# Two of the first loads of a decoder step move from SyncE's DMA queue to ScalarE's

## The chip, the cores and the metric

The kernel runs on the 8 cores of one Trainium2 chip. Each core has TensorE (PE in the profile, with its weight loads as PEld), VectorE (DVE), ScalarE (ACT), GpSimd (POOL) and SyncE (SP), and 16 DMA engines that carry what any of these engines issues. SyncE and ScalarE each issue into a DMA queue of their own; the profile calls SyncE's q1 and ScalarE's q10. The metric is the time of one execution on the device, in microseconds, of the slowest core. Every core computes its own share and none waits for another.

## The reference

The reference is one inference step of a decoder layer. All tokens, a prompt of 1024 with 16 meta tokens in front and 8 sequences of 8 new tokens, go through one combined projection, pooling and latent attention, an output projection and a squared-ReLU MLP:

```python
xn = rms_norm(x, g_attn)
u_pool, q_lat, c_kv, k_r, gate_logits = split(xn @ w_in, IN_SPLITS)   # D_MODEL = 1024
c_kv = rms_norm(c_kv, g_kv_lat)                                        # 256 wide
k_r = apply_rope(k_r, cos, sin)                                        # 32 wide
q = rms_norm(q_lat, g_q_lat) @ w_uq                                    # q_lat 384 wide
...
h = x + (g_pool * pool_out + g_att * attn_out) @ w_o
z = relu(rms_norm(h, g_mlp) @ w_ff1)
y = h + (z * z) @ w_ff2
```

What matters here is the beginning: the projection of x onto the key latents and rotary keys (288 columns) and the query latents (384 columns), summed over the 1024 features of x.

## The kernel before, in words

Each core takes 128 of the prompt's tokens and one sequence of new tokens as its own, and needs the key latents of all others too. x lies in DRAM turned, features first: 8 chunks (`KD`) of 128 features, each with `XCOLS` = 1104 token columns. The first stage, called the front here, goes over the chunks k = 0 to 7. In each, TensorE multiplies x's chunk with the chunk of `w_lat` (128 features by 288 + 384 columns) and adds into PSUM.

Four engines work on one chunk. ScalarE rounds x into `xh` (L1145) and the first 288 weight columns into `wh` (L1149) and squares x (L1152). VectorE scales the core's own columns into `xg` (L1505) and forms the remainders `xl` (L1511) and `wl` (L1515). TensorE then runs the query latents (L573, six matmuls) and the own latents (L566 and L567), which need `xg` and the raw weights, and after them the latents of the other 8 token tiles (L560, three matmuls a tile, 24 a chunk), which need `xh`, `xl`, `wh` and `wl`.

The raw data come by DMA into `x_raw`, which holds 4 chunks (`XBUF`), and `w_raw`. Chunk 0 comes in pieces, so that work can begin early: x's columns 0 to `SOON` = 336, `SOON` to `MID` = 720, and `MID` to 1104, and the weights' columns 0 to 288 and 288 to 672. Every later chunk is one transfer of x (552 KB) and one of the weights (336 KB). All loads but two are issued by SyncE, in the order of its program (L380 to L389); ScalarE's program begins with two of its own, the scale columns `cols` (L1135) and the second piece of chunk 0's weights (L1136). After these its program goes on to a table load and its arithmetic.

The semaphore `front_in[k]` counts 16 for each of chunk k's two transfers, so 32 means that both are there; for k = 1 and later ScalarE and VectorE wait for 32 before they touch either. The last piece of chunk 0's x has the semaphore `last_in`. Before chunk 4's x is issued SyncE waits until chunk 0's has been used, since it goes into the same place. Behind the front follow the keys and queries, the cached pages, the attention, the output projection and the MLP, whose weights SyncE streams through a ring of 8 places.

Of the kernel before, what the change touches and what calls it, by code (L numbers as in the profile page):

```python
# [65 lines left out]
XCOLS = OTHER_AT + OTHERS  # L66
# [88 lines left out]
def program(nc, A, Y):  # L155
# [44 lines left out]
    w_raw, x_sq = f_r("w_raw", [P, KD, LAT]), f_r("x_sq", [P, 2, XCOLS])  # L200
# [15 lines left out]
    x_raw = x_r("x_raw", [P, XBUF, XCOLS])  # L216
# [57 lines left out]
    front_in = [sem(f"front_in{k}") for k in range(KD)]  # L274
# [20 lines left out]
    S = {k: sem(k) for k in names}  # L295

    def slot(i):
        return ring[:, i % SLOTS, :]
# [17 lines left out]
    MID = TILES[5][0] + TILES[5][1]  # L316
# [36 lines left out]
    def used(i):  # L353

        if i < T_UKT:
            return S["proj"], i + 1
        if i < T_UV:
            return S["qt_p"], 1
        if i < T_O:
            return S["uv"], H  # L360
        if i < T_FF:
            return S["o"], i - T_O + 1
        f = next(f for f in range(NF) if i in (w1_tile(f), w2_tile(f)))
        return (S["w1"] if i == w1_tile(f) else S["w2"]), f + 1
# [11 lines left out]
    with nc.Block() as block:  # L376

        @block.sync
        def _(sp):
            sp.dma_start(x_raw[:, 0, 0:SOON], A["xT"][:, 0, 0:SOON]).then_inc(front_in[0], 16)  # L380
            sp.dma_start(w_raw[:, 0, 0:KVR], A["w_lat"][:, 0, 0:KVR]).then_inc(S["wq_in"], 16)
            sp.dma_start(x_raw[:, 0, SOON:MID], A["xT"][:, 0, SOON:MID]).then_inc(S["late_in"], 16)
            sp.dma_start(x_raw[:, 0, MID:XCOLS], A["xT"][:, 0, MID:XCOLS]).then_inc(S["last_in"], 16)
            for k in range(1, KD):
                if k >= XBUF:
                    sp.wait_ge(S["sq"], through(k - XBUF))
                    sp.wait_ge(S["xl"], through(k - XBUF))
                sp.dma_start(x_raw[:, k % XBUF, :], A["xT"][:, k, :]).then_inc(front_in[k], 16)
                sp.dma_start(w_raw[:, k, :], A["w_lat"][:, k, :]).then_inc(front_in[k], 16)  # L389
            sp.dma_start(wq[:], A["w_uk"]).then_inc(S["wq_in"], 16)  # L390
            for i in range(NSTREAM):
                if i < XBUF:

                    sp.wait_ge(S["sq"], through(KD - XBUF + i))
                    sp.wait_ge(S["xl"], through(KD - XBUF + i))
                elif i == XBUF:
                    sp.wait_ge(S["lat_p"], NT - 1)
                elif i == SLOTS:
                    sp.dma_start(w_uq[:], A["w_uq"]).then_inc(S["uq_in"], 16)
                elif i == SLOTS + 2:  # L400
                    sp.dma_start(wpm[:], A["w_pool_map"]).then_inc(S["wpm_in"], 16)
                if i >= SLOTS:
                    sp.wait_ge(*used(i - SLOTS))
                if i == T_O + 2:
                    assert [(T_O + n) % SLOTS for n in (2, 3, 4)] == [HIGH_SLOT, HIGH_SLOT + 1, HIGH_SLOT + 2]
                    sp.wait_ge(S["pv"], H // 2)
                sp.dma_start(slot(i), A["stream"][i]).then_inc(ring_in[i % SLOTS], 16)
                if i == T_UKT + 1:

                    sp.wait_ge(S["proj"], T_UKT)  # L410
                    sp.dma_start(kT[QK:ROWS, :, :], A["key_rows"]).then_inc(S["mask_in"], 16)
                    sp.dma_start(qT[QK:ROWS, :, 0:NEW_AT], A["query_rows"]).then_inc(S["mask_in"], 16)
                    sp.wait_ge(S["po"], KD)
                    sp.dma_start(tri_raw[:], A["tri"]).then_inc(S["mask_in"], 16)
                    sp.wait_ge(S["gp"], 1)
                    sp.dma_start(x_own[:], A["xT"][:, :, OWN_AT:OWN_AT + TOK]).then_inc(S["xo_in"], 16)
            for a in range(0, KD, 3):
                b = min(a + 3, KD)
                sp.wait_ge(S["y"], b)
                sp.dma_start(Y["yT"][:, a:b], y_out[:, a:b]).then_inc(S["y_stored"], 16)  # L420
            sp.wait_ge(S["y_stored"], 16 * 3)
            sp.wait_ge(S["stored"], 16 * 4)
# [625 lines left out]
        def _(act):  # L1048
# [85 lines left out]

            act.dma_start(cols[:], A["cols"]).then_inc(S["cols_in"], 16)  # L1135
            act.dma_start(w_raw[:, 0, KVR:LAT], A["w_lat"][:, 0, KVR:LAT]).then_inc(S["w0_in"], 16)  # L1136
            act.wait_ge(S["ident"], 1)
            nc.scalar.activation(rstd_b[:, 0:1], ones[:, 0:1], ACT.Sqrt).then_inc(S["warm"], 1)
            act.wait_ge(S["cols_in"], 16)
# [742 lines left out]
```

## Time and profile before

| what | us |
| --- | --- |
| median of 3 runs | 387.73 (387.67 to 387.81) |
| the profiled execution | 387.86 |
| its span on the slowest core (core 3) | 386.0 |
| spans of all cores | 385.5 to 386.0 |
| PE busy | 375.1 (97%) |
| DVE busy | 173.8 (45%) |
| ACT busy | 138.3 (36%) |

The span runs from the first to the last instruction of the slowest core; the 1.86 us between it and the profiled execution's time lie around the instructions. All times inside the trace are counted from the span's start. Busy shares are averages over a program whose stages have different limits.

### The profile page before, as it was taken

The numbers are of one execution on the slowest core, as the hardware profiler recorded it, in microseconds if no ns is written. First come the engines' busy times: TensorE is split into PE (matmuls) and PEld (weight loads), VectorE is DVE, ScalarE is ACT, GpSimd is POOL, SyncE is SP. The second block draws the span as 40 slices with busy tenths as digits, with TensorE's granted clock in tenths as the row PEclk, the third lists the DMA queues.
The fourth block names the chain that finished last, engine by engine and source line by source line (L and its number), as shares of the span: only waits on it lengthen the run. The fifth ranks groups of instructions, "written<-read, shape, count | busy, mean of one in ns | idle before, by whom it ended". The sixth has DMA issues, their size and how long they took to land.

```text
span 386.0 us, 7451 instructions; the slowest of 8 cores (385.5 to 386.0 us)
## 1 busy us (share of the span) xinstructions
PE 375.1 (97%) x3001; PEld 358.8 (93%) x3001; DVE 173.8 (45%) x426; ACT 138.3 (36%) x312; POOL 42.4 (11%) x78
## 2 busy tenths in 40 slices
PE   5999999999999999999999999999999999999996
PEld 5899999888999999999897987899999999999996
DVE  2577686278454866666576863633000000000002
ACT  4656313257767665563554440112000000000000
POOL 1040125224615000100000000000000000000000
PEclk9999999999999999999999999999999999999999
DMA  7997399996342700000000000899889898998941
GB/s 189 324 258 255 90 285 332 307 302 192 118 109 47 197 0 2 0 2 3 0 2 0 2 2 0 219 317 312 263 267 289 293 282 274 295 281 287 293 149 58
DMA packets 20424, 66.55 MB, mean 172 GB/s; under 512 B 2516, under 2 KB 4740, under 8 KB 20260
## 3 DMA queue, kind: packets, MB, share of 16 engines
q1 hardware_dynamic: 18342, 60.42, 50.5%
q0 software_dynamic: 1760, 5.45, 5.5%
q8 instruction: 24, 0.39, 0.5%
q10 hardware_dynamic: 288, 0.21, 0.2%
q14 instruction: 10, 0.08, 0.1%
HBM read 65.25 MB, written 0.82 MB: 171 GB/s over the span
## 4 chain that ended last, share of the span: by engine, by line
PE 92%; DVE 3%; DMA 2%; issue 1%; SPq 1%; ACT 0%; DVEq 0%; ACTq 0%
PE ps L1024 15%; PE ps L1033 15%; PE ps L677 10%; PE ps L799 7%; PE ps L800 6%; PE ps L560 6%; PE ps L1006 4%; PE ps L624 3%; PE ps L883 2%; PE ps L657 2%; DMA w_raw<-in_w_lat 2%; PE ps L719 2%; PE ps L932 2%; PE ps L826 2%; PE ps L891 2%; PE ps L900 2%
## 5 line engine op out<-in xcount | busy, mean ns | idle before, releaser
L1024 PE MATMUL ps<-hg,ring 128*128 128x136 f32 x512 | 64.4, 279 | 0.0
L1033 PE MATMUL ps<-z,ring 128*128 128x136 f32 x512 | 64.2, 279 | 0.0
L1024 PEld LDWEIGHTS ps<-hg,ring 128*128 128x128 f32 x512 | 61.6, 190 | 0.0
L1033 PEld LDWEIGHTS ps<-z,ring 128*128 128x128 f32 x512 | 61.5, 190 | 0.0
L1735 DVE SCALAR_TENSOR_TENSOR z<-ps,rstd_h 128x136 f32<-128x136 f32 x32 | 9.5, 299 | 100.3 <-PE ps L1024 100.3
L1318 ACT ACTIVATE z<-z 128x136 f32<-128x136 f32 x32 | 10.0, 316 | 102.8 <-PE ps L1033 101.4
L677 PE MATMUL ps<-xg,ring 128*128 128x136 f32 (+1 forms) x320 | 42.4, 286 | 0.2 <-DVE gate_a L1470 0.2
L677 PEld LDWEIGHTS ps<-xg,ring 128*128 128x128 f32 x320 | 40.2, 190 | 2.3 <-issue 1.6
L1271 ACT ACTIVATE s_sq<-ps 128x512 f32<-128x512 f32 x32 | 19.1, 598 | 23.9 <-PE ps L800 23.9
L799 PE MATMUL ps<-wqh,s_ch 128*128 128x320 f32 x64 | 22.2, 346 | 0.0
L1640 DVE TENSOR_REDUCE s_ss<-s_sq 128x8 f32<-128x512 f32 x32 | 21.6, 676 | 0.0
L560 PE MATMUL ps<-wh,xh 128*128 128x288 f32 x64 | 20.6, 322 | 0.9 <-DVE wl L1515 0.9
L799 PE MATMUL ps<-wqh,s_cl 128*128 128x320 f32 x64 | 20.1, 313 | 0.0
L799 PE MATMUL ps<-wql,s_ch 128*128 128x320 f32 x64 | 19.9, 311 | 0.0
L560 PE MATMUL ps<-wl,xh 128*128 128x288 f32 x64 | 19.6, 306 | 0.0
L560 PE MATMUL ps<-wh,xl 128*128 128x288 f32 x64 | 19.3, 302 | 0.0
L800 PE MATMUL ps<-wql,s_ch 128*128 128x256 f32 x64 | 18.0, 281 | 0.0
L800 PE MATMUL ps<-wqh,s_cl 128*128 128x256 f32 x64 | 18.0, 281 | 0.0
L800 PE MATMUL ps<-wqh,s_ch 128*128 128x256 f32 x64 | 18.0, 281 | 0.0
L1443 DVE TENSOR_REDUCE st<-hsq 128x8 f32<-128x768 f32 (+2 forms) x9 | 10.2, 1128 | 14.7 <-ACT hsq L1089 13.0
L1636 DVE TENSOR_TENSOR s_sum<-ps,s_rope 128x64 f32<-128x64 f32 x32 | 7.2, 224 | 20.8 <-ACT s_sq L1271 15.6
L1006 PE MATMUL ps<-merged,ring 128*128 128x136 f32 x128 | 15.0, 279 | 0.0
(277 smaller groups left out, 726.3 us busy)
## 6 DMA issues: line engine op xcount, KB each, us to landing
ring<-in_stream SPq DMA_DIRECT2D x95, 512.0 KB, 5.9
x_raw<-in_xT SPq DMA_DIRECT2D x7, 552.0 KB, 9.1
w_raw<-in_w_lat SPq DMA_DIRECT2D x7, 336.0 KB, 9.8
w_uq<-in_w_uq SPq DMA_DIRECT2D x1, 1152.0 KB, 11.9
x_own<-in_xT SPq DMA_DIRECT2D x1, 544.0 KB, 6.4
wq<-in_w_uk SPq DMA_DIRECT2D x1, 512.0 KB, 11.6
wpm<-in_w_pool_map SPq DMA_DIRECT2D x1, 512.0 KB
out_yT<-y_out SPq DMA_DIRECT2D x2, 204.0 KB, 2.2
```

What stands on the lines that cost most here:

```text
L560: last = nc.tensor.matmul(ps[:, bank, 0:KVR], x[:, k % 2, keys], w[:, k, :], start=k == 0 and n == 0 and bank in (0, 1, 4), stop=k == KD - ...
L624: last = nc.tensor.matmul(ps[:, 6, :].rearrange("p (a n) -> p a n", a=2), c[:, p % 2, rc, :], halves(w, rc), start=rc == 0 and n == 0, sto ...
L677: last = nc.tensor.matmul(ps[:, project_bank(n), SIDE:SIDE + hi - lo], slot(n)[:, k * P:(k + 1) * P], xg[:, k, lo:hi], start=k == 0, stop= ...
L799: nc.tensor.matmul(ps[:, bank, 0:KV + HQ], keys, w[:, rc, 0:KV + HQ], start=first, stop=end)
L800: last = nc.tensor.matmul(ps[:, bank + 1, 0:KV], keys, w[:, rc, KV + HQ:2 * KV + HQ], start=first, stop=end)
L1006: last = nc.tensor.matmul(ps[:, 5 + j % 2, 0:TOK], slot(T_O + j)[:, k * P:(k + 1) * P], merged[:, k, :], start=k == 0, stop=k == KD - 1)
L1024: last = nc.tensor.matmul(ps[:, 3 + f % 3, 0:TOK], slot(w1_tile(f))[:, k * P:(k + 1) * P], hg[:, k, :], start=k == 0, stop=k == KD - 1)
L1033: last = nc.tensor.matmul(ps[:, j // 3, (j % 3) * TOK:(j % 3 + 1) * TOK], slot(w2_tile(f))[:, j * P:(j + 1) * P], z2[:, f % 2, :], start=f ...
L1271: nc.scalar.activation(s_sq[:, t % 2, :].rearrange("p (a n) -> p a n", a=2), ps[:, 3 + 2 * (t % 2):5 + 2 * (t % 2), 0:KV], ACT.Square).the ...
L1318: nc.scalar.activation(z2[:, f % 2, :], z[:, f % 2, :], ACT.Square).then_inc(S["z2"], 1)
L1443: nc.vector.tensor_reduce(st[0:r, p, 0, a:2 * H], hsq[0:r, a * QK:2 * H * QK].rearrange("p (h d) -> p h d", d=QK), AX.X, ALU.add).then_inc ...
L1640: nc.vector.tensor_reduce(s_ss[:, H * t:H * (t + 1)], s_sq[:, t % 2, :].rearrange("p (h d) -> p h d", d=NOPE), AX.X, ALU.add).then_inc(S[" ...
```

## The change

SyncE no longer issues the last piece of chunk 0's x, nor chunk 1's weights. ScalarE issues both, right behind its first two loads and ahead of its table load. What is loaded, where it goes and which semaphore it counts on stay as they were. Behind the two added lines the numbers of ScalarE's lines are higher by 2.

```diff
@@ -380,13 +380,13 @@
             sp.dma_start(x_raw[:, 0, 0:SOON], A["xT"][:, 0, 0:SOON]).then_inc(front_in[0], 16)
             sp.dma_start(w_raw[:, 0, 0:KVR], A["w_lat"][:, 0, 0:KVR]).then_inc(S["wq_in"], 16)
             sp.dma_start(x_raw[:, 0, SOON:MID], A["xT"][:, 0, SOON:MID]).then_inc(S["late_in"], 16)
-            sp.dma_start(x_raw[:, 0, MID:XCOLS], A["xT"][:, 0, MID:XCOLS]).then_inc(S["last_in"], 16)
             for k in range(1, KD):
                 if k >= XBUF:
                     sp.wait_ge(S["sq"], through(k - XBUF))
                     sp.wait_ge(S["xl"], through(k - XBUF))
                 sp.dma_start(x_raw[:, k % XBUF, :], A["xT"][:, k, :]).then_inc(front_in[k], 16)
-                sp.dma_start(w_raw[:, k, :], A["w_lat"][:, k, :]).then_inc(front_in[k], 16)
+                if k > 1:
+                    sp.dma_start(w_raw[:, k, :], A["w_lat"][:, k, :]).then_inc(front_in[k], 16)
             sp.dma_start(wq[:], A["w_uk"]).then_inc(S["wq_in"], 16)
@@ -1134,6 +1134,8 @@
             act.dma_start(cols[:], A["cols"]).then_inc(S["cols_in"], 16)
             act.dma_start(w_raw[:, 0, KVR:LAT], A["w_lat"][:, 0, KVR:LAT]).then_inc(S["w0_in"], 16)
+            act.dma_start(x_raw[:, 0, MID:XCOLS], A["xT"][:, 0, MID:XCOLS]).then_inc(S["last_in"], 16)
+            act.dma_start(w_raw[:, 1, :], A["w_lat"][:, 1, :]).then_inc(front_in[1], 16)
             act.wait_ge(S["ident"], 1)
             nc.scalar.activation(rstd_b[:, 0:1], ones[:, 0:1], ACT.Sqrt).then_inc(S["warm"], 1)
```

On SyncE, at the start of its program (the shapes tell the transfers apart: 336 and 384 columns are pieces of chunk 0's x, 288 of its weights, 1104 a whole chunk of x, 672 of weights), this stands in a row before:

```order
L380 DMA x_raw<-in_xT 128x336
L381 DMA w_raw<-in_w_lat 128x288
L382 DMA x_raw<-in_xT 128x384
L383 DMA x_raw<-in_xT 128x384
L388 DMA x_raw<-in_xT 128x1104
L389 DMA w_raw<-in_w_lat 128x672
```

and this after the change:

```order
L380 DMA x_raw<-in_xT 128x336
L381 DMA w_raw<-in_w_lat 128x288
L382 DMA x_raw<-in_xT 128x384
L387 DMA x_raw<-in_xT 128x1104 x2
L389 DMA w_raw<-in_w_lat 128x672
```

Chunk 1's x has moved up one place, and chunk 2's x and weights two places.

On ScalarE, at the start of its program, this stands in a row before:

```order
L1135 DMA cols<-in_cols 128x24
L1136 DMA w_raw<-in_w_lat 128x384
L1138 ACT_TABLE_LOAD
L1138 ACTIVATE rstd_b<-ones 128x1
L1145 ACTIVATE xh<-x_raw,cols 128x176
```

and this after the change:

```order
L1135 DMA cols<-in_cols 128x24
L1136 DMA w_raw<-in_w_lat 128x384
L1137 DMA x_raw<-in_xT 128x384
L1138 DMA w_raw<-in_w_lat 128x672
L1140 ACT_TABLE_LOAD
L1140 ACTIVATE rstd_b<-ones 128x1
L1147 ACTIVATE xh<-x_raw,cols 128x176
```

Two issues stand between the second piece of weights and the table load. The orders of TensorE, VectorE and GpSimd are the same.

## Rows read from the trace of the kernel before

**Rows 1.** The page's chain that ended last, its shares by engine.

```profile
PE 92%; DVE 3%; DMA 2%; issue 1%; SPq 1%; ACT 0%; DVEq 0%; ACTq 0%
```

**Rows 2.** Chain of waits, 3 to 24 us: start us, length us, what.

```profile
3.08 8.27 DMA w_raw<-in_w_lat
...
11.37 1.09 ACT xh L1145
...
18.73 3.17 PE ps L560 x24
...
23.10 3.15 PE ps L560 x24
```

**Rows 3.** Timeline of PE, 11.6 to 17.4 us: start us, length us, instruction, idle before.

```profile
11.61 0.29 PE L560 MATMUL ps<-wh,xl 128*128 128x288 f32 x1
11.82 0.93 PE L573 MATMUL ps<-xg,w_raw 128*128 128x136 f32 x6
...
14.16 0.37 PE L560 MATMUL ps<-wh,xh 128*128 128x288 f32 x1 [0.90 <-DVE wl L1515]
...
17.26 0.29 PE L560 MATMUL ps<-wh,xl 128*128 128x288 f32 x1
...
17.39 0.85 PE L573 MATMUL ps<-xg,w_raw 128*128 128x136 f32 x6
```

**Rows 4.** Timeline of SyncE's queue, the issues from 1.6 to 3.5 us.

```profile
1.67 0.42 SPq L382 DMA_DIRECT2D x_raw<-in_xT  x1
2.13 0.43 SPq L383 DMA_DIRECT2D x_raw<-in_xT  x1
2.60 0.43 SPq L388 DMA_DIRECT2D x_raw<-in_xT  x1
3.08 0.43 SPq L389 DMA_DIRECT2D w_raw<-in_w_lat  x1
```

**Rows 5.** DMA issues of 1.67 and 2.60 us: number, size, us to landing.

```profile
x_raw<-in_xT SPq DMA_DIRECT2D x1, 192.0 KB, 4.9
...
x_raw<-in_xT SPq DMA_DIRECT2D x1, 552.0 KB, 6.9
```

**Rows 6.** DMA packets, MB by queue, in turn 3 to 4, 4 to 5, 5 to 6, 6 to 7 us.

```profile
q1 hardware_dynamic: 122, 0.13, 73.1%
q10 hardware_dynamic: 135, 0.19, 50.6%
...
q1 hardware_dynamic: 41, 0.06, 69.8%
...
q1 hardware_dynamic: 134, 0.19, 68.7%
...
DMA packets 131, 0.28 MB, mean 282 GB/s; under 512 B 17, under 2 KB 94, under 8 KB 131
```

**Rows 7.** DMA packets and rate, from 7 to 11 and from 11 to 20 us.

```profile
DMA packets 329, 1.09 MB, mean 273 GB/s; under 512 B 32, under 2 KB 32, under 8 KB 329
...
DMA packets 945, 2.99 MB, mean 332 GB/s; under 512 B 106, under 2 KB 106, under 8 KB 945
```

**Rows 8.** Timeline, 3.6 to 16.5 us: rows of ACT, DVE and PE.

```profile
3.60 0.44 ACT L1145 ACTIVATE xh<-x_raw,cols 128x176 fp32r<-128x176 f32 x1 [0.43 <-DMA cols<-in_cols]
...
4.40 0.44 ACT L1149 ACTIVATE wh<-w_raw 128x288 fp32r<-128x288 f32 x1 [0.36 <-DMA w_raw<-in_w_lat]
...
4.88 0.46 DVE L1515 TENSOR_TENSOR wl<-w_raw,wh 128x288 fp32r<-128x288 f32 x1 [0.40 <-ACT wh L1149]
...
6.90 0.64 PE L560 MATMUL ps<-wh,xh 128*128 128x288 f32 x1
...
7.35 0.62 DVE L1511 SCALAR_TENSOR_TENSOR xl<-x_raw,cols,xh 128x384 fp32r<-128x384 f32 x1 [2.01 <-ACT xh L1145]
...
8.54 0.44 PE L560 MATMUL ps<-wh,xh 128*128 128x288 f32 x1
...
16.06 0.45 DVE L1515 TENSOR_TENSOR wl<-w_raw,wh 128x288 fp32r<-128x288 f32 x1
```

## The prediction, written before the changed kernel ran

> **What bounds the kernel now.** I first read the page's chain that ended last. The reader is to see that TensorE carries 92% of it and DMA 2% [rows 1]; 2% of the 386.0 us span is some 8 us, so there is about one wait for data to look for. The chain in order of time shows it: one piece of 8.27 us, the transfer of weights that SyncE issues at 3.08 us, which ends at 11.35 us; ScalarE starts `xh` of chunk 1 at 11.37 us on its landing [rows 2]. From `xh` it goes through VectorE's `xl` and `wl` to TensorE, whose first L560 of chunk 1 starts at 14.16 us after 0.90 us idle, put down to `wl` [rows 3]. From the landing to that matmul it is 14.16 − 11.35 = 2.81 us of work that the change doesn't touch.
>
> Next I asked how much TensorE loses there in all. In the steady state a chunk takes 23.10 − 18.73 = 4.37 us [rows 2]. From the last L560 of chunk 0 (11.61) to the last of chunk 1 (17.26) it is 5.65 us [rows 3]. The loss is 5.65 − 4.37 = 1.28 us, more than the idle 0.90 us, because the pipeline is also filled anew. **1.28 us is the most that an earlier landing of chunk 1 can bring.** From there to the end of the span the chain is nearly all TensorE's, so what is won or lost here moves the end by as much.
>
> Last I read the DMA side. The transfer of chunk 1's weights has ahead of it in its queue two pieces of chunk 0's x and chunk 1's x [rows 4]. The piece issued at 1.67 us takes 4.9 us to land (6.6 us), and chunk 1's x, issued at 2.60 us, 6.9 us (9.5 us) [rows 5]. Chunk 1 is there when both of its transfers are, so its weights are the last to come, by 11.35 − 9.5 = 1.85 us. Between 3 and 4 us q1 carries 122 packets and q10 135, side by side. From 4 to 5 us q1 carries 41, and from 5 to 6 us, alone, 134 [rows 6]. The small packets thus seem bound by a pace per queue, about 130 in a microsecond, and not by bytes: 0.32 MB go in the microsecond with two queues, 0.19 MB in that with one.
>
> **The change part by part.**
>
> *Two issues more on ScalarE.* At SyncE an issue and the gap behind it take 2.13 − 1.67 = 0.46 us [rows 4], so two push ScalarE's table load and all behind it by 0.92 us. Its first `xh` had waited 0.43 us for `cols`, so it starts 0.92 − 0.43 = 0.49 us later; `wh` had waited 0.36 us, so it starts 0.13 us later or, as the work between has not shrunk, at most 0.49 us. VectorE's `wl` then ends at 4.88 + 0.46 + 0.49 = 5.83 us at the latest, against TensorE's first L560 at 6.90 us [rows 8]. The cover is 1.07 us, so I take nothing; without it the 0.49 us would be on the path.
>
> *Two issues fewer on SyncE.* Chunk 1's x is issued 0.46 us earlier, and its weights on ScalarE's queue at about 1.65 + 0.46 = 2.1 us, where the 1.65 us is the end of ScalarE's two first issues, told by SyncE's pace, and not at 3.08 us. By itself that is worth nothing: the data of these transfers do not flow before 6 us.
>
> *Chunk 0's middle and last piece side by side.* Each is 128 packets of 1.5 KB. From 5 to 6 us 134 packets go, and in the next microsecond 94 of under 2 KB, while 131 − 94 = 37 of chunk 1's x go too, with part of the bytes [rows 6]. So 228 small packets take some 1.9 us. At the pace of two queues, 122 + 135 = 257 in a microsecond, they take 0.89 us: 1.0 us is saved. But the bytes of chunk 1's x that had already moved by then have still to go: 37 packets of 4.4 KB are 0.16 MB, some counted only in part, at 273 GB/s [rows 7] 0.5 us. Net: 1.0 − 0.5 = 0.5 us.
>
> *Chunk 1's x and weights side by side.* Both start behind as many packets of the same size, so they should run level, and what counts is their sum: 888 KB, or 0.909 MB. At 273 GB/s that is 3.3 us, as before; at the 332 GB/s of 11 to 20 us [rows 7] it would be 2.7 us. The trace has no stretch with large packets on both queues, so the bounds are 0 and 0.6 us won; and a loss, where the weights fall behind x (third rival). The nearest row is q1's own in the same stretch, 273 GB/s, so I take 0.1 us.
>
> *The middle piece, which now shares.* It lands at 6.6 us and its `xl` ends at 7.35 + 0.62 = 7.97 us; TensorE wants it for its seventh matmul at 8.54 us [rows 8]. Cover: 0.57 us. It should land earlier, not later; nothing.
>
> *What is late next.* Chunk 2's `wl` ends at 16.06 + 0.45 = 16.51 us [rows 8], and TensorE's L560 of chunk 2 starts at 18.73 us by the chain. A gain of 1.28 us still leaves 0.9 us, even if chunk 2 came no earlier.
>
> *Sum.* 0.5 + 0.1 = 0.6 us, less than the 1.28 us that can be had. Against the profiled execution: span 386.0 − 0.6 = 385.4 us, time 387.86 − 0.6 = 387.26 us. The profiled execution is 0.13 us above the median of 387.73 us; from the median it is **387.1 us**.
>
> **The rivals.**
>
> *Full gain.* Between 4 and 5 us the DMA engines carry only 41 packets on q1 [rows 6]. If that pause is q1's own, ScalarE's queue carries chunk 0's last piece through it and is at chunk 1's weights when SyncE's is still at chunk 0. Then chunk 1 lands over 1.28 us earlier, TensorE never waits, and the time is 387.73 − 1.28 = 386.45 us. For it: q10 ran beside q1 before. Against: q1's pause begins as q10 ends its work, so it may be of both. The same end is reached by the 0.6 us bound of the term above.
>
> *Nothing changes.* The 16 DMA engines are the same, and what limits them from 5 to 7 us may be common to both queues; then chunk 1 lands when the same bytes are through, at 11.35 us, and the time is 387.73 us. For it: the order of the bytes is nearly the same, and the big packets run at up to 282 GB/s from 6 us on. Against: 257 packets in the microsecond with two queues. The Trainium skill speaks for this rival (DMA: Bandwidth & Descriptors, "Issuing engines are not separate DMA queues"): transfers started by several engines end up on the same 16 DMA engines, and starting them from more than one saves only the sequencer's issue time. By that rule the time would stay at 387.7 us; the row from 3 to 4 us does not agree with it for small packets, and I give it the smaller chance.
>
> *Slower: the weights fall behind x's next chunk.* SyncE's queue now has chunk 2's x right behind chunk 1's. If ScalarE's queue lags, packets of chunk 2's x go between those of chunk 1's weights. Place: the landing of `front_in[1]`. Price: with a lag of a whole transfer all of chunk 2's x, 0.565 MB at 273 GB/s = 2.07 us, goes ahead of the weights; that is 0.26 us for each eighth of a transfer. Against the 0.6 us gained, the sign turns at a lag of between two and three eighths, and at the whole the time is 387.73 + 2.07 − 0.6 = 389.2 us. For it: before, q10's packets came a little later than q1's. Against: both queues have the same number of packets ahead.
>
> **How the numbers follow.** Forecast (0.3 to 1.0 us gained): 0.45. Full gain: 0.23. Nothing changes (within 0.3 us): 0.22. Slower: 0.10. Of no change a measurement can tell 0.2%, here 0.78 us. Faster by more: the full gain and the upper end of the forecast, 0.23 + 0.14 = 0.37. Slower by more: 0.07 of the last rival's 0.10. Within: 0.56. The range goes from the full gain to a small loss, 386.4 to 388.0 us.
>
> **What the profile after would show.** Right: q10's packets beside q1's from 5 us on at over 200 in a microsecond; `xh` of chunk 1 starts at 10.5 to 11.0 us; TensorE's idle before the first L560 of chunk 1 falls from 0.90 us to some 0.3 us; the end of the span moves with it. Full gain: no idle there, and 4.4 us from last L560 to last L560. No change: `xh` again at 11.3 us. The forecast is wrong if `xh` starts after 11.4 us, if ScalarE's new issues take longer than 1 us together and TensorE's first L560 moves from 6.90 us, or if the gain at chunk 1 is there but the span does not end earlier, as then something later absorbs it.

## The result: slower by 0.3%, and the profile after

The median of 16 runs is 388.62 us, against 387.72 us of 16 runs of the kernel before on the same chip. Some executions of either kernel show a lower granted clock on several cores and take several per cent longer (420.7 us here), and the ratios and core spans below leave them out. The ratio is 1.0031, with a 95% interval from 1.0021 to 1.0040: slower, where 387.1 us and "earlier by 0.6 us" had been forecast, and above the upper end of the range, 388.0 us. The profiled execution took 388.75 us.

The head of the page of the kernel after, the busy times and the chain that ended last:

```profile
span 386.9 us, 7451 instructions; the slowest of 8 cores (386.1 to 386.9 us)
...
PE 375.9 (97%) x3001; PEld 359.6 (93%) x3001; DVE 174.0 (45%) x426; ACT 138.3 (36%) x312; POOL 42.5 (11%) x78
...
PE 93%; DVE 3%; DMA 2%; issue 1%; ACT 0%; SPq 0%; DVEq 0%; ACTq 0%
```

The shares are those of [rows 1] but for a point. The place of the loss shows in the chain of waits in order of time (start, length, what), of core 6, the slowest of the kernel after:

```profile
1.66 6.95 DMA x_raw<-in_xT
...
8.64 0.62 ACT xh L1147
...
9.36 0.63 DVE xl L1513
...
10.03 4.38 PE ps L560 x18
...
15.60 3.15 PE ps L560 x24
```

This is another chain than [rows 2]. It no longer goes through chunk 1's weights; it goes through the **middle piece of chunk 0's x**, issued at 1.66 us and landed at 8.62 us, where [rows 5] had 4.9 us from issue to landing. Behind it 18 matmuls take 4.38 us, 0.24 us each, while the 24 of the next chunk take 3.15 us, 0.13 us each. TensorE's timeline of the same core shows both:

```profile
9.03 0.44 PE L560 MATMUL ps<-wh,xl 128*128 128x288 f32 x1
10.03 0.61 PE L560 MATMUL ps<-wh,xh 128*128 128x288 f32 x1 [0.56 <-DVE xl L1513]
...
13.55 0.45 PE L560 MATMUL ps<-wh,xl 128*128 128x288 f32 x1
13.79 0.35 PE L560 MATMUL ps<-wh,xh 128*128 128x288 f32 x1
13.98 0.29 PE L560 MATMUL ps<-wl,xh 128*128 128x288 f32 x1
14.12 0.29 PE L560 MATMUL ps<-wh,xl 128*128 128x288 f32 x1
14.25 0.86 PE L573 MATMUL ps<-xg,w_raw 128*128 128x136 f32 x6
...
15.33 0.40 PE L560 MATMUL ps<-wh,xh 128*128 128x288 f32 x1
```

TensorE waits 0.56 us for `xl` of the middle piece. It then runs one matmul in 0.24 us, the lower of its two paces (288 columns in 0.24 us is 1.2 GHz), until 13.79 us, although the profile gives a granted clock of 1.00 for these stretches. In the kernel before, on core 3, chunk 0 ended at the higher pace: its last matmul starts at 11.61 us [rows 3], here at 14.12 us.

ScalarE's queue did what the diff says, and the delay of its program was as worked out. ScalarE's and SyncE's timeline of core 6:

```profile
1.66 0.43 SPq L382 DMA_DIRECT2D x_raw<-in_xT  x1
1.68 0.45 ACTq L1137 DMA_DIRECT2D x_raw<-in_xT  x1
2.14 0.91 SPq L387 DMA_DIRECT2D x_raw<-in_xT  x2
2.16 0.45 ACTq L1138 DMA_DIRECT2D w_raw<-in_w_lat  x1
2.64 1.28 ACT L1140 ACT_TABLE_LOAD   x1 [2.64 <-issue]
...
8.64 0.62 ACT L1147 ACTIVATE xh<-x_raw,cols 128x384 fp32r<-128x384 f32 x1 [2.65 <-DMA x_raw<-in_xT]
...
11.58 1.08 ACT L1147 ACTIVATE xh<-x_raw,cols 128x944 fp32r<-128x944 f32 x1 [1.00 <-DMA w_raw<-in_w_lat]
```

One core does not tell it, since the cores differ among themselves in both kernels. TensorE starts between 4.6 and 5.7 us before and between 4.4 and 5.6 us after, on whichever core. So I read every core's timeline. "Landed" is when the last of the transfer's 16 parts is counted; times in us:

| core, kernel after | TensorE starts | middle piece landed | idle before its tile, and that tile's first matmul | higher pace from | chunk 1 landed | last L560 of chunk 1 | span |
| --- | --- | --- | --- | --- | --- | --- | --- |
| 0 | 4.91 | 7.84 | 0.67, 0.40 | 7.9 | 11.56 | 17.46 | 386.1 |
| 1 | 5.28 | 8.17 | 0.18, 0.61 | 10.9 | 11.76 | 17.66 | 386.2 |
| 2 | 4.41 | 7.90 | 0.96, 0.40 | 9.6 | 12.26 | 18.18 | 386.8 |
| 3 | 5.51 | 7.90 | 0 | 9.4 | 11.85 | 17.76 | 386.6 |
| 4 | 4.54 | 7.93 | 0.68, 0.61 | 12.9 | 11.45 | 17.67 | 386.4 |
| 5 | 5.61 | 8.59 | 0.27, 0.61 | 10.6 | 11.70 | 17.61 | 386.2 |
| 6 | 5.35 | 8.62 | 0.56, 0.61 | 13.8 | 11.56 | 18.46 | 386.9 |
| 7 | 5.05 | 8.38 | 0.61, 0.61 | 13.3 | 11.75 | 18.11 | 386.8 |
| mean | 5.08 | 8.17 | | | 11.74 | 17.87 | 386.5 |
| mean before | 5.17 | 6.69 | 0 on all | 9.9 (7.5 to 11.7) | 11.06 | 17.01 | 385.7 |

Two things are to be seen. First, chunk 1 lands 0.7 us later on the mean, and on cores 0 to 3 and 5 TensorE's first L560 of chunk 1 follows the landing by the same 2.8 us as before, 14.37 after 11.56 us on core 0: there the landing is the loss. Second, on cores 4, 6 and 7 the wait for the middle piece fell into the lower pace (the waiting tile's first matmul takes 0.61 us and not 0.40), and the higher pace came only at 12.9 to 13.8 us. Cores 6 and 7 are among the three slowest for that. The device's time is that of the slowest core, so scatter costs too: over 15 runs the mean core span is 386.33 us against 385.7, 0.6 us more, and the mean of each run's slowest core 387.11 against 386.0, 1.1 us more (the kernel before gives 385.7 and 386.0 to 386.2 us in its runs beside the experiments).

And the DMA side. What the engines moved hardly differs (KB finished by a time, from all packets, mean of 8 cores):

| by | 5 us | 6 us | 7 us | 8 us | 9 us | 10 us | 11 us |
| --- | --- | --- | --- | --- | --- | --- | --- |
| before | 593 | 752 | 971 | 1228 | 1525 | 1792 | 2071 |
| after | 593 | 732 | 960 | 1226 | 1495 | 1794 | 2085 |

The second queue brought no byte forward. Only which bytes came first changed.

### The profile page after: what moved, and what is told of

Its sections match the earlier page's. It is cut to its first block, busy times and chain, and to the rows that moved or that the text cites. A ratio compares the mean times of both kernels' runs of the same rounds, so it can differ in the third digit from the quotient of the medians.

```text
span 386.9 us, 7451 instructions; the slowest of 8 cores (386.1 to 386.9 us)
## 1 busy us (share of the span) xinstructions
PE 375.9 (97%) x3001; PEld 359.6 (93%) x3001; DVE 174.0 (45%) x426; ACT 138.3 (36%) x312; POOL 42.5 (11%) x78
## 4 chain that ended last, share of the span: by engine, by line
PE 93%; DVE 3%; DMA 2%; issue 1%; ACT 0%; SPq 0%; DVEq 0%; ACTq 0%
PE ps L1024 15%; PE ps L1033 15%; PE ps L677 10%; PE ps L799 7%; PE ps L560 7%; PE ps L800 6%; PE ps L1006 4%; PE ps L624 3%; PE ps L883 2%; PE ps L657 2%; PE ps L719 2%; PE ps L932 2%; DMA x_raw<-in_xT 2%; PE ps L826 2%; PE ps L891 2%; PE ps L900 2%
## 5 line engine op out<-in xcount | busy, mean ns | idle before, releaser
L560 PE MATMUL ps<-wh,xh 128*128 128x288 f32 x64 | 21.2, 331 | 0.6 <-DVE xl L1513 0.6
L560 PE MATMUL ps<-wl,xh 128*128 128x288 f32 x64 | 19.9, 311 | 0.0
L560 PE MATMUL ps<-wh,xl 128*128 128x288 f32 x64 | 19.8, 309 | 0.0
L1513 DVE SCALAR_TENSOR_TENSOR xl<-x_raw,cols,xh 128x944 fp32r<-128x944 f32 (+2 forms) x10 | 10.0, 1005 | 12.1 <-ACT xh L1147 12.1
```

The lines of the kernel that those rows point to most:

```text
L560: last = nc.tensor.matmul(ps[:, bank, 0:KVR], x[:, k % 2, keys], w[:, k, :], start=k == 0 and n == 0 and bank in (0, 1, 4), stop=k == KD - ...
```

## The experiments

Three theories. **A**: the two queues share one pace; the middle piece, with a second transfer beside it, lands late, and TensorE waits in chunk 0. **B**: chunk 1 lands late, since what the other queue has ready goes between. **C**: ScalarE's program starts later. Each run is compared with runs of the kernel before on the same chip. The table has the means over 8 cores of the profiled execution, and, of all runs, the mean core span and the mean of the slowest core, each as a difference from the kernel before (us). e5, a first form of e9, gave no result; e8 and e12, with two executions each that count, stand in their own sections. e7 has three that count, the others 9 to 15.

| kernel | middle piece landed | chunk 1 landed | last L560 of chunk 1 | mean core span | slowest core | ratio (95%) |
| --- | --- | --- | --- | --- | --- | --- |
| before | 6.69 | 11.06 | 17.01 | 0 | 0 | 1 |
| after | 8.17 | 11.74 | 17.87 | +0.6 | +1.1 | 1.0031 (1.0021 to 1.0040) |
| e1 last piece alone | 8.27 | 11.28 | 17.29 | +0.2 | +0.5 | 1.0012 (1.0003 to 1.0022) |
| e2 weights alone | 8.62 | 11.22 | 17.85 | +0.5 | +0.9 | 1.0023 (1.0013 to 1.0032) |
| e3 next chunk held | 8.21 | 10.85 | 16.83 | +0.1 | +0.6 | 1.0018 (1.0009 to 1.0026) |
| e10 held shorter | 8.01 | 11.44 | 17.42 | +0.3 | +0.5 | 1.0013 (1.0003 to 1.0023) |
| e6 before, held | 6.82 | 11.14 | 17.12 | +0.1 | +0.2 | 1.0004 (0.9995 to 1.0013) |
| e4 rest in one | 7.96 | 11.13 | 17.05 | 0.0 | +0.1 | 1.0004 (0.9995 to 1.0013) |
| e9 idle issues | 7.03 | 11.22 | 17.13 | 0.0 | −0.1 | 1.0000 (0.9991 to 1.0008) |
| e11 swapped | 7.92 | 11.21 | 17.14 | 0.0 | 0.0 | 1.0000 (0.9990 to 1.0010) |
| e7 issued later | 6.91 | 15.68 | 22.04 | +5.2 | +5.6 | 1.0151 (1.0133 to 1.0169) |
| e14 change, x alone | 8.21 | x 11.24, weights 11.71 | 17.15 | +0.1 | +0.4 | 1.0014 (1.0004 to 1.0024) |
| e13 before, x alone | 6.91 | | 16.27 | −0.9 | −0.6 | 0.9984 (0.9974 to 0.9994) |

### e1: only the last piece moves

```diff
             sp.dma_start(x_raw[:, 0, SOON:MID], A["xT"][:, 0, SOON:MID]).then_inc(S["late_in"], 16)
-            sp.dma_start(x_raw[:, 0, MID:XCOLS], A["xT"][:, 0, MID:XCOLS]).then_inc(S["last_in"], 16)
...
             act.dma_start(w_raw[:, 0, KVR:LAT], A["w_lat"][:, 0, KVR:LAT]).then_inc(S["w0_in"], 16)
+            act.dma_start(x_raw[:, 0, MID:XCOLS], A["xT"][:, 0, MID:XCOLS]).then_inc(S["last_in"], 16)
```

> Only the last piece of chunk 0's x goes to ScalarE's queue; chunk 1's weights stay on SyncE's, behind chunk 1's x. Theory A (the two queues share one pace for small packets, so the middle piece, which now has the last piece beside it, lands late and TensorE stalls in chunk 0): the middle piece lands at about 8.2 us as after the whole change, against 6.7 us before (mean of the cores), TensorE waits for it, and the time is 388.0 to 388.3 us. Theory B (chunk 1's weights are held up by packets of chunk 2's x, which SyncE's queue has ready beside them): here the weights are ahead of chunk 2's x in one queue again, so chunk 1 lands at 11.1 us as before, not at 11.7 us, and the time is 387.7 us within 0.2. Theory C (ScalarE's program starts later by its issues): half of the delay, 0.1 to 0.4 us slower.

The median is 388.46 us. The middle piece lands at 8.27 us, as A says, and chunk 1 at 11.28 us, 0.2 us and not 0.7 us later than before, as B says: with chunk 1's weights back behind its x in one queue most of that loss is gone. What is left goes with the late middle piece, though the median lies 0.2 us above the 388.0 to 388.3 us that the expectation gave for A. It sits on single cores; this is TensorE on core 0, the slowest:

```profile
9.75 0.61 PE L559 MATMUL ps<-wh,xh 128*128 128x288 f32 x1 [0.83 <-DVE xl L1511]
...
13.28 0.44 PE L559 MATMUL ps<-wh,xl 128*128 128x288 f32 x1
13.52 0.33 PE L559 MATMUL ps<-wh,xh 128*128 128x288 f32 x1
```

It waited 0.83 us at the lower pace and kept that pace up to 13.5 us; its span is 386.7 us, the others' 385.7 to 386.2 us.

### e2: only the weights move

```diff
-                sp.dma_start(w_raw[:, k, :], A["w_lat"][:, k, :]).then_inc(front_in[k], 16)
+                if k > 1:
+                    sp.dma_start(w_raw[:, k, :], A["w_lat"][:, k, :]).then_inc(front_in[k], 16)
...
+            act.dma_start(w_raw[:, 1, :], A["w_lat"][:, 1, :]).then_inc(front_in[1], 16)
```

> Only chunk 1's weights go to ScalarE's queue; the last piece of chunk 0's x stays on SyncE's ahead of chunk 1's x. Theory A: the weights' packets now go beside the middle piece's, which lands at about 8 us or later; TensorE stalls in chunk 0; 388.0 to 388.4 us. Theory B: the weights have a lead, so it is chunk 1's x that lands last, and nothing of chunk 2 goes ahead of it; chunk 1 lands at 11.1 us or a little earlier; were B all of the loss, the time would be 387.7 us or less.

The median is 388.92 us. Chunk 1 lands at 11.22 us, as B had it. The middle piece comes later than in any other run, at 8.62 us, with 336 KB beside it and not 192 KB, and with it comes most of the whole change's loss: +0.5 us mean, +0.9 us slowest. The median is 0.5 us above the forecast's upper end of 388.4 us. Three cores waited 0.60 to 1.36 us at the lower pace; on core 6, span 387.5 us, chunk 0 never left it:

```profile
10.05 0.61 PE L561 MATMUL ps<-wh,xh 128*128 128x288 f32 x1 [0.60 <-DVE xl L1513]
...
14.29 0.41 PE L561 MATMUL ps<-wh,xl 128*128 128x288 f32 x1
14.54 0.87 PE L574 MATMUL ps<-xg,w_raw 128*128 128x136 f32 x6
```

### e3 and e10: the whole change, with the next chunk held back

```diff
             for k in range(1, KD):
+                if k == 2:
+                    sp.wait_ge(S["last_in"], 16)      # e3; in e10: sp.wait_ge(S["wl"], 1)
```

> The whole change, and SyncE waits until chunk 0's last piece has landed before it issues chunk 2's x. Theory B: chunk 2's x can no longer go between the packets of chunk 1's weights until about 9.5 us, so chunk 1 lands at 11.1 us or earlier instead of 11.7 us, and 0.6 us of the 0.9 us come back: 388.0 us or less. Theory A alone: the middle piece still lands at 8.2 us, chunk 1 still at about 11.7 us, and the time stays at 388.4 to 388.7 us.

> The whole change, and SyncE issues chunk 2's x only when VectorE has done wl of chunk 0, at about 5.8 us, instead of at 2.6 us (with the whole change) or at 8.4 us (held until the last piece landed). Theory B: chunk 1 lands earlier than with the whole change (11.7 us), at 11.0 to 11.4 us on the mean of the cores, and chunk 2 by 14.7 us, so that it is not late on any core, as it was at 16.1 us on two cores with the longer hold; the loss of mean core span falls from 0.6 us to 0.1 to 0.3 us, and what is left is theory A's, with the middle piece at 8.2 us: time 388.1 to 388.4 us. Without B the mean core span stays 0.6 us above before.

e3's median is 388.47 us and e10's 388.51 us. Chunk 1's landing follows the hold: 11.74 us without, 11.44 us when chunk 2's x is issued at 5.9 us on the mean, 10.85 us when at 8.4 us. The middle piece stays at 8.0 to 8.2 us. So packets of the next chunk do hold up chunk 1, which is B. The packets can also be counted: a packet of x of a whole chunk has 4416 bytes, so what is through beyond chunk 1's 128 of these is chunk 2's. When the last data packet of chunk 1's weights is through, so many of chunk 2's x are through already (mean of 8 cores):

| kernel | chunk 2's x packets through | last data packet of chunk 1's weights | chunk 1 landed |
| --- | --- | --- | --- |
| before | 45 | 10.68 | 11.06 |
| after | 75 | 11.14 | 11.74 |
| e10 held shorter | 63 | 10.94 | 11.44 |
| e3 next chunk held | 6 | 10.41 | 10.85 |

The 30 packets more in the kernel after are 0.13 MB, at 273 GB/s [rows 7] an estimated 0.5 us, and the last data packet is 0.46 us later. Some packets of chunk 2 go ahead in the kernel before too.

In e3 the time came back less than expected (388.47 us, where 388.0 us or less had been given for B and this value for A alone), and the landing, not the time, tells the two apart. The hold was too long: ScalarE on core 3, span 386.3 us, has chunk 1 at 10.78 us and then waits for chunk 2:

```profile
10.78 1.09 ACT L1149 ACTIVATE xh<-x_raw,cols 128x944 fp32r<-128x944 f32 x1 [0.45 <-DMA w_raw<-in_w_lat]
...
16.23 1.09 ACT L1149 ACTIVATE xh<-x_raw,cols 128x944 fp32r<-128x944 f32 x1 [3.02 <-DMA w_raw<-in_w_lat]
```

In e10 chunk 2 was in time (14.1 us on the mean) and the mean core span came down from +0.6 to +0.3 us; the two slowest cores, 3 and 5, are again those that waited (0.70 and 0.68 us) at the lower pace. The median of e10 lies 0.1 us above its forecast of 388.1 to 388.4 us.

### e4: one transfer of 3 KB packets for two of 1.5 KB

```diff
-            sp.dma_start(x_raw[:, 0, SOON:MID], A["xT"][:, 0, SOON:MID]).then_inc(S["late_in"], 16)
-            sp.dma_start(x_raw[:, 0, MID:XCOLS], A["xT"][:, 0, MID:XCOLS]).then_inc(S["last_in"], 16)
+            sp.dma_start(x_raw[:, 0, SOON:XCOLS], A["xT"][:, 0, SOON:XCOLS]).then_inc(S["late_in"], 16)
```

> The kernel before, with the middle and the last piece of chunk 0's x as one transfer of 128 packets of 3 KB on SyncE's queue instead of two of 128 packets of 1.5 KB; all else as before. If packets and not bytes set the pace from 5 to 7 us (theory A's ground), 128 packets fewer at some 130 in a microsecond let chunk 1 land up to 1 us earlier, at 10.3 us on the mean of the cores, the piece itself lands at 7 us, and the time falls by 0.2 to 0.6 us, to 387.1 to 387.5 us, less than the 1 us because on some cores TensorE is then still at chunk 0. If bytes set the pace, chunk 1 lands at 11.1 us as before and the time is 387.7 us or, with the middle piece later, above.

387.89 us: no gain. The transfer landed at 7.96 us, the last piece before at 7.73 us, and chunk 1 at 11.13 us against 11.06 us. With half the packets the same bytes took as long. The number of packets was not what set the pace, so the prediction's "about 130 packets in a microsecond" was a description and no limit. This expectation, my last version of that idea, missed.

### e6: the kernel before, held likewise

```diff
             for k in range(1, KD):
+                if k == 2:
+                    sp.wait_ge(S["late_in"], 16)
```

> The kernel before, and SyncE waits until the middle piece of chunk 0's x has landed (about 6.7 us) before it issues chunk 2's x. Theory B in its wider form (packets of chunk 2 take bandwidth from what is left of chunk 1, in one queue too, since faster DMA engines run ahead): chunk 1 lands at 10.6 us instead of 11.1 us on the mean of the cores, chunk 2 not later than 14.3 us, and the time falls by 0.1 to 0.4 us, unless TensorE is then still at chunk 0 on the slowest core. If in one queue the order alone protects chunk 1, it lands at 11.1 us as before and the time is 387.8 us, or above if chunk 2 comes late.

387.82 us, chunk 1 at 11.14 us: the hold brings nothing. That does not refute B's wider form, since the hold kept nothing back: it was over at 6.8 us on the mean, and chunk 2's first x packet starts between 9.1 and 9.5 us, as in the kernel before. 51 of chunk 2's x packets are through ahead of chunk 1's last data packet, 45 in the kernel before. So the order in one queue does not keep the next chunk back wholly either. How much a longer hold would bring with one queue was not run; in e3, with two queues, chunk 1 lands 0.2 us earlier than in the kernel before.

### e7: the two loads issued later

```diff
-            act.dma_start(x_raw[:, 0, MID:XCOLS], A["xT"][:, 0, MID:XCOLS]).then_inc(S["last_in"], 16)
-            act.dma_start(w_raw[:, 1, :], A["w_lat"][:, 1, :]).then_inc(front_in[1], 16)
...
                 nc.scalar.activation(sq_sum[:, a:b] if k == 0 else x_sq[:, k % 2, a:b], x_raw[:, k % XBUF, a:b], ACT.Square).then_inc(S["sq"], 1)
+                if n == 0:
+                    act.dma_start(x_raw[:, 0, MID:XCOLS], A["xT"][:, 0, MID:XCOLS]).then_inc(S["last_in"], 16)
+                    act.dma_start(w_raw[:, 1, :], A["w_lat"][:, 1, :]).then_inc(front_in[1], 16)
```

> The whole change, but ScalarE issues its two loads only behind its work on chunk 0's first piece, at about 5.5 us. Theory A: the middle piece has the pace to itself again and lands at 6.7 us, so TensorE does not wait for it. Theory B: chunk 1's weights are now still later behind chunk 2's x, and chunk 1 lands at 12 us or later; the time is 388.5 us or more. If the loss had been the stall in chunk 0 alone (A without B), the time would come back to 387.8 us.

Slower by 1.5%; the profiled execution took 392.68 us. The middle piece lands at 6.91 us again and TensorE has no wait for it, as A had it. Now TensorE waits 2.4 to 4.6 us for the last piece, and chunk 1 lands 4.6 us later than before. ScalarE on core 0:

```profile
5.67 0.33 ACTq L1154 DMA_DIRECT2D x_raw<-in_xT  x1
...
6.04 0.73 ACTq L1155 DMA_DIRECT2D w_raw<-in_w_lat  x1
6.82 0.61 ACT L1145 ACTIVATE xh<-x_raw,cols 128x384 fp32r<-128x384 f32 x1 [0.33 <-DMA x_raw<-in_xT]
...
13.76 0.61 ACT L1145 ACTIVATE xh<-x_raw,cols 128x384 fp32r<-128x384 f32 x1 [5.91 <-DMA x_raw<-in_xT]
...
16.01 1.08 ACT L1145 ACTIVATE xh<-x_raw,cols 128x944 fp32r<-128x944 f32 x1 [1.23 <-DMA w_raw<-in_w_lat]
```

A piece of 192 KB, issued at 5.67 us with nothing else in its queue, is there only at 13.7 us, when all of chunk 2 (888 KB, on SyncE's queue) is, at 13.2 us on the mean. The packets of core 0 say more. From 5.7 to 10.1 us only q1 moves any; the piece's first packet starts at 10.13 us, 4.5 us after its issue. From there to its last, 10.13 to 13.14 us, both queues move:

```profile
q1 hardware_dynamic: 213, 0.67, 62.9%
q10 hardware_dynamic: 163, 0.26, 32.3%
```

So an empty queue of its own did not let it start at once. It was not strictly in the order of issue either: SyncE had issued chunk 3's loads at 3.85 and 4.92 us, ahead of the piece, and they landed behind it (16.4 us on the mean). Not all of this run's loss is the landing. The granted clock falls to 0.50 on every core, in the long wait or behind it, and the last L560 of chunk 1 comes 6.36 us after chunk 1's landing, where the kernel before has 5.95 us.

### e8: chunk 0's weights in one transfer

```diff
-            sp.dma_start(w_raw[:, 0, 0:KVR], A["w_lat"][:, 0, 0:KVR]).then_inc(S["wq_in"], 16)
...
-            act.dma_start(w_raw[:, 0, KVR:LAT], A["w_lat"][:, 0, KVR:LAT]).then_inc(S["w0_in"], 16)
+            act.dma_start(w_raw[:, 0, :], A["w_lat"][:, 0, :]).then_inc(S["w0_in"], 16)
```

(with the waits for the first piece changed to `w0_in`)

> The kernel before, with chunk 0's weights as one transfer of 128 packets of 2.7 KB on ScalarE's queue instead of two of 128 packets each on the two queues. If the number of packets sets the pace up to 5 us, TensorE starts earlier than the mean of 5.2 us before, by up to 0.4 us, and the middle piece lands earlier than 6.7 us; chunk 1 lands as much earlier, and the time falls by 0.1 to 0.4 us. If bytes set it, TensorE starts as before, but wh begins later and the time is 387.8 us or 0.1 to 0.2 us above.

Two executions count, both at 389.4 us, too few for an interval. The expectation missed by far. TensorE starts at 7.1 us on the mean instead of 5.2 us, as SyncE's queue, one transfer shorter, has the middle piece (landed at 6.42 us) beside the weights. Core 3:

```profile
8.17 1.73 PE L572 MATMUL ps<-xg,w_raw 128*128 128x136 f32 x6 [8.17 <-DMA w_raw<-in_w_lat]
```

This looks like theory A at another transfer: what is needed first lands late when the other queue has something ready.

### e9: two issues that carry next to nothing

```diff
+            act.dma_start(fold[0:1, 0:8], A["cols"][0:1, 0, :]).then_inc(S["y_stored"], 16)
+            act.dma_start(fold[0:1, 8:16], A["cols"][0:1, 0, :]).then_inc(S["y_stored"], 16)
```

(with the waits on `y_stored`, late in the program, raised to match)

> The kernel before, with two issues more on ScalarE in the places where the change puts its two, but each carries 32 bytes to one partition of an unused tile instead of a load that is moved. VectorE waits for them before it fills that tile, late in the program. Theory C (ScalarE's later start costs): the table load and the first xh start 0.5 us later, TensorE's first L560 moves or it waits in chunk 0, and the time is 0.2 to 0.5 us above before. Theories A and B: only what is in the queues beside and ahead matters; the middle piece lands at 6.7 us and chunk 1 at 11.1 us as before (means of the cores), TensorE's first L560 comes 2.3 us behind its first matmul as before, and the time is 387.8 us within 0.2.

387.90 us, ratio 1.0000. ScalarE's timeline of core 0 has the delay:

```profile
1.68 0.54 ACTq L1137 DMA_DIRECT2D fold<-in_cols  x1
2.25 0.23 ACTq L1138 DMA_DIRECT2D fold<-in_cols  x1
2.51 1.28 ACT L1140 ACT_TABLE_LOAD   x1 [2.51 <-issue]
```

The table load starts at 2.51 us, nearly as late as in the kernel after (2.64 us); in the kernel before it starts at 1.68 us. It costs nothing. C falls; this term of the prediction was right.

### e11: the two pieces swapped on SyncE

```diff
-            sp.dma_start(x_raw[:, 0, SOON:MID], A["xT"][:, 0, SOON:MID]).then_inc(S["late_in"], 16)
             sp.dma_start(x_raw[:, 0, MID:XCOLS], A["xT"][:, 0, MID:XCOLS]).then_inc(S["last_in"], 16)
+            sp.dma_start(x_raw[:, 0, SOON:MID], A["xT"][:, 0, SOON:MID]).then_inc(S["late_in"], 16)
```

> The kernel before, with the last piece of chunk 0's x issued ahead of the middle one, both on SyncE; nothing else moves. This makes the middle piece late (some 7.7 us instead of 6.7 us) and leaves chunk 1 alone (11.1 us). Theory A by itself: TensorE waits for the middle piece by up to 0.6 us on the cores that started it early; since chunk 1's landing sets the end on most cores, the mean core span rises by less than 0.15 us, but where TensorE's pace rises late a core can end 0.5 us or more above the others: the time is 387.8 to 388.1 us. If the wait in chunk 0 had no price at all, time and scatter of the cores stay as before.

387.99 us, ratio 1.0000: the middle piece is at 7.92 us, nearly as late as in the kernel after, and it costs nothing. The waits are 0.21 to 0.52 us on three cores, and no core's pace rises later than 11.7 us. So a middle piece as late as this is not dear by itself. In the kernel after, e1, e2 and e10, where it lands 0.1 to 0.7 us later still, the slow cores are mostly those that waited 0.56 us or more at the lower pace; the last section collects them.

### e14: which half of chunk 1 is late

```diff
-            act.dma_start(w_raw[:, 1, :], A["w_lat"][:, 1, :]).then_inc(front_in[1], 16)
+            act.dma_start(w_raw[:, 1, :], A["w_lat"][:, 1, :]).then_inc(S["uq_in"], 16)
```

(against the kernel after; the waits for chunk 1 split as in e12)

> The whole change, with chunk 1's x and weights on semaphores of their own. Theory B in the form that in two queues the two transfers of chunk 1 run level and both are held up: chunk 1's x lands shortly before its weights, at 11 us or later instead of 9.5 us, so its separate use gains at most 0.3 us of mean core span, and the time stays 388.3 us or above. If only the weights are late and x lands at 9.5 to 10 us as before, the separate use saves 0.8 us or more and the time comes to 387.8 us.

388.06 us. With a semaphore each, chunk 1's x lands at 11.24 us and its weights at 11.71 us (means). In e12, the same on the kernel before, they land at 9.87 us and 11.21 us. So **x is held up most, by 1.4 us**, as the weights beside it take their share, and the weights are late by 0.5 us. ScalarE on core 0:

```profile
11.50 1.08 ACT L1147 ACTIVATE xh<-x_raw,cols 128x944 fp32r<-128x944 f32 x1 [1.33 <-DMA x_raw<-in_xT]
```

The expectation was right on which transfer is late and too low on the gain: the separate use took 0.5 us off the mean core span of the change, not at most 0.3 us, and the time came below 388.3 us. Part of that may be chance in the middle piece, which I did not separate: in this run's profile no core kept the lower pace past 11.2 us.

### e12 and e13: a version that beats both

```diff
-                sp.dma_start(w_raw[:, k, :], A["w_lat"][:, k, :]).then_inc(front_in[k], 16)
+                sp.dma_start(w_raw[:, k, :], A["w_lat"][:, k, :]).then_inc(S["uq_in"] if k == 1 else front_in[k], 16)
...
-    part_in = lambda k, a: (S["late_in" if a == SOON else "last_in"], 16) if a else (front_in[k], 32 if k else 16)
+    part_in = lambda k, a: (S["late_in" if a == SOON else "last_in"], 16) if a else (front_in[k], 32 if k > 1 else 16)
-    raw_in = lambda k: (front_in[k], 32) if k else (S["wq_in"], 16)
+    raw_in = lambda k: (front_in[k], 32) if k > 1 else (S["uq_in" if k else "wq_in"], 16)
```

> An attempt to beat both. The kernel before, with chunk 1's weights counted on a semaphore of their own (that of w_uq, which then waits for 32), so that ScalarE and VectorE begin xh, xg and xl of chunk 1 when its x has landed (9.5 us in the trace of before) and not when its weights have too (11.1 us on the mean of the cores). All transfers as before. If the chain from chunk 1's landing to TensorE is what bounds the cores, only wh and wl (some 1 us) are left behind the landing, TensorE's first L560 of chunk 1 moves from 13.9 to 13.1 us on the mean, the mean core span falls by 0.6 to 0.8 us, and the time by 0.2 to 0.6 us, to 387.2 to 387.6 us, since the slowest core is then one whose TensorE is still at chunk 0. If TensorE's chunk 0 bounds the slowest core already, the time stays at 387.7 us while the mean core span falls.

> The same kernel as in e12 (the kernel before, with chunk 1's x and weights on semaphores of their own), for an interval: mean core span 0.9 us below before (384.9 against 385.75 us in e12), time 0.3 to 0.5 us below before, 387.4 to 387.6 us.

All transfers stay as in the kernel before; only the wait is split (TensorE's wait for w_uq, which shares the semaphore, goes from 16 to 32). Two executions of e12 count, 387.45 and 387.53 us, with a mean core span 0.9 us below before; too few for an interval. e13, the same kernel, has 387.29 us median of 11, 0.1 us below its forecast, and a ratio of 0.9984 (0.9974 to 0.9994): **faster than before by 0.16%**, and than the change. ScalarE and TensorE on core 0 of e13:

```profile
10.29 1.08 ACT L1145 ACTIVATE xh<-x_raw,cols 128x944 fp32r<-128x944 f32 x1 [1.41 <-DMA x_raw<-in_xT]
11.28 0.43 ACT L1149 ACTIVATE wh<-w_raw 128x288 fp32r<-128x288 f32 x1
...
11.22 0.96 PE L573 MATMUL ps<-xg,w_raw 128*128 128x136 f32 x6 [0.17 <-DMA w_raw<-in_w_lat]
...
13.08 0.37 PE L560 MATMUL ps<-wh,xh 128*128 128x288 f32 x1 [0.41 <-DVE wl L1515]
```

`xh` of chunk 1 starts at its x's landing, and when the weights come only `wh` and `wl` are left. The mean core gained 0.9 us but the slowest 0.6 us: on cores 1 and 6 of this profile, whose TensorE started at 5.8 to 6.0 us, chunk 0 itself ends at 12.7 and 12.9 us and sets the time.

## Why the prediction was wrong

*What bounds the kernel.* Right: chunk 1's landing, and the 2.8 us behind it. The ceiling of 1.28 us was read from core 3 alone, though. Before, TensorE starts between 4.6 and 5.7 us and comes to the higher pace between 7.5 and 11.7 us, depending on the core, and on core 4 chunk 0's last L560 starts at 12.77 us; 1.2 us later, at 13.98 us, comes its first of chunk 1. That core had next to nothing to win. e13, which takes most of the wait away, brought the mean core 0.9 us and the slowest core 0.6 us; whether the slowest could have had more no run shows.

*The two issues on ScalarE*: cost nothing, right (e9).

*"Chunk 0's middle and last piece side by side", −0.5 us*: **this is the step that failed.** It took the 257 packets of 3 to 4 us [rows 6] for the sum of two paces. It measured 0: by 7 us 960 KB were through against 971 KB, halving the packets changed nothing (e4), and the last piece, which was to come earlier, landed at 8.38 us on the mean, against 7.73 us before. In core 6's trace of the kernel after, 3 to 4 us, 5 to 6 us and 6 to 7 us with both queues busy read:

```profile
DMA packets 145, 0.18 MB, mean 181 GB/s; under 512 B 6, under 2 KB 145, under 8 KB 145
...
DMA packets 52, 0.08 MB, mean 78 GB/s; under 512 B 1, under 2 KB 52, under 8 KB 52
...
DMA packets 157, 0.27 MB, mean 271 GB/s; under 512 B 15, under 2 KB 138, under 8 KB 157
```

A slow microsecond is there with either queue order, 0.06 MB from 4 to 5 us before (48 packets in all) and 0.08 MB from 5 to 6 us here, so it belongs to both queues. What it is I can't say from these traces.

Two readings beside this step were loose as well. The 228 small packets hold 30 of under 512 B (13 from 5 to 6 us, 17 from 6 to 7 us [rows 6]), which are no part of the pieces, and 0.16 MB at 273 GB/s are 0.6 us, not 0.5 us. And the 9.5 us for chunk 1's x is the time when 16 of the 32 counts of `front_in[1]` were in, from whichever transfer; counted on its own, x lands at 9.87 us (e12).

*"The middle piece … should land earlier, not later"*: wrong, from the same cause. It lands 1.5 us later (6.69 to 8.17 us), beyond the cover of 0.57 us. Every run that put a full transfer beside it on the other queue has it at 8.0 to 8.6 us (e1, e2, e3, e10, e14).

*"Chunk 1's x and weights side by side", −0.1 us*: +0.7 us. The rate did not change, 1794 KB by 10 us against 1792 KB; the bytes that had to be there were fewer among them. Sharing alone would let both land where the later one did; that it went beyond is the next chunk's x, as the holds (11.74, 11.44, 10.85 us) and the packets of chunk 2 that are through ahead (75, 63, 6, and 45 before) show. The prediction's own sign of being wrong came: `xh` of chunk 1 starts at 11.58 us on core 6, after 11.4 us.

*The rivals.* The slower one had the right sign, place and cause, chunk 2's x going between, but only the weights in mind, and it held 0.10 of the chances; e14 shows that x is held up more. "Nothing changes" was right on the total rate, and so was the rule of the Trainium skill named beside it (DMA: Bandwidth & Descriptors, "Issuing engines are not separate DMA queues"): the engines moved the same bytes in the same time. Its conclusion that the time stays does not follow, since with the same bytes another order came. No case had the stall in chunk 0 as a path to the end, nor the pace of TensorE behind it.

*How the loss divides.* With the middle piece late and chunk 1 nearly in time (e1, e2) the slowest core loses 0.5 and 0.9 us; with chunk 1 early or less late and the middle piece late (e3, e10) 0.6 and 0.5 us; with both late, 1.1 us. The parts do not add up exactly, as the slowest core is now one and now the other. That the wait at the lower pace is what keeps the pace low was not tried by itself, only seen to go with it.

## What to carry to other kernels

A second DMA queue gave no bandwidth here; it only let later transfers in beside earlier ones. While the DMA engines are the limit, keep what is needed first alone and in order in one queue (which holds later transfers back in the main and not wholly: 45 packets against 75), and look for the gain in the wait instead: let each consumer wait for the one transfer that it reads. Before taking a ceiling from one core's trace, read the same three or four times on all cores, since the slowest one may be bound by something else.

## What the runs showed of the hardware

- A load of 192 KB, issued at 5.67 us on a queue that had nothing else in it, moved no packet before 10.13 us and landed at 13.7 us (e7, core 0). From 10.13 to 13.14 us q1 moved 213 packets and q10 163. The Trainium skill (DMA: Bandwidth & Descriptors, "Queues, rings and completion order") has each DMA engine alternate between the queues that have work, a packet at a time. From 10.13 us on the trace agrees in the main. What held the first packet back for 4.5 us, while q1 went on, no run here shows.
- In one queue too, packets of a later transfer finish before the last of an earlier one: 45 of chunk 2's x, on the mean of 8 cores, ahead of chunk 1's last data packet in the kernel before, and 51 in e6.
- In the profiles of the kernel after, e1, e2 and e10, nine cores waited 0.56 to 1.36 us for the middle piece while at the lower pace of 1.2 GHz. On all nine the pace rose only 8.3 to 10.6 us after TensorE's first matmul. On the other cores of every profile but e7's it rose at most 6.2 us after it. Cores that had reached the higher pace before a wait of up to 1.5 us (the next matmul takes 0.40 us) did not lose it; core 0 of e2 did, behind a wait of 1.74 us (granted clock 0.50 from 12 to 14 us). In e7, with waits of 2.4 to 4.6 us, the granted clock fell to 0.50 on all eight cores. Otherwise it reads 1.00 in these stretches, also where the matmuls come at 0.24 us and not at 0.13 us, so their spacing is what tells the pace there.
- TensorE's start differs by more than 1 us from core to core and from run to run in the same kernel (4.6 to 5.7 us before), with the landing of chunk 0's weights.
